# Early weight loads behind x blocks, separate norm sums, smaller score tiles and a second activation buffer in a hybrid decoder layer

### What does this kernel compute?

```python
def reference(x, ...):                       # x: (8, 4096, 1024) float32
    # half-step FFN, D_FF = 2816
    x = x + 0.5 * swiglu_ffn(rmsnorm(x, ffn1_norm), ffn1_w_in, ffn1_w_out)
    # parallel gated mixing: one projection to conv (2048), q (1024), k, v (256 each), two gates
    h = rmsnorm(x, mix_norm)
    u_conv, q, k, v, g_conv, g_attn = jnp.split(h @ w_in, idx, axis=-1)
    a = conformer_conv(u_conv, ...)          # GLU, depthwise conv of width 31, layernorm, silu, projection
    b = sliding_window_gqa(q, k, v, ...)     # 16 query heads of 64, 4 kv heads, window 128, bias, sinks
    merged = jax.nn.sigmoid(g_conv) * a + jax.nn.sigmoid(g_attn) * b
    x = x + merged @ w_out
    x = x + 0.5 * swiglu_ffn(rmsnorm(x, ffn2_norm), ffn2_w_in, ffn2_w_out)
    return x
```

### Which lines change?

The first 16 norms keep their sums, means and reciprocal roots in 64-byte places of their own instead of four to a place. The first weight piece is asked for once x block 0 has landed, the second once block 2 has, and the other four of the first quarter once block 3 is scaled; before, the first had no such condition and the others waited for block 3's landing. The larger score tiles of 128 keys are cut into two of 64, and the scheduler's cost of a score group is set from 0.57 to 0.47. The last tile's transposed load has a second buffer and is issued one tile earlier than before; the second FFN uses its transposed buffers in another order. The very last store is made in two halves. In the second quarter of each FFN, the weight loads wait for the first tile's whole up-projection instead of its first chunk (for the second FFN).

```diff
--- before.py
+++ after.py
@@ -431,7 +431,7 @@
     xM = [buf("xM%d" % i, [0, 4, 108, 8, 12][i], [D], F32) for i in range(5)]
     wM = [buf("wM%d" % i, 8 + 4 * i, [KC, 256], BF16) for i in range(8)]
     wO = [buf("wO%d" % i, 40 + 4 * i, [2, D], BF16) for i in range(4)]
-    cact = buf("cact", 56, [KC, T], BF16)
+    cacts = [buf("cact%d" % i, [56, 88][i], [KC, T], BF16) for i in range(2)]
     mg = buf("mg", 64, [KC, T], BF16)
 
     sm = 214
@@ -541,13 +541,18 @@
         dve(lambda e: e.tensor_scalar_mul(out=qkg.t[:, 1:2], in0=qkg.t[:, 1:2], scalar1=8.0), [qkg.v()], [qkg.v()], 2)
 
     norm_n = [0]
-
-    def norm_block(xblk, gain, xn_out, junk, use_pool):
-
-        k = norm_n[0] % 16
-        norm_n[0] += 1
-        s_, m_, r_ = ssb[k // 4], msb[k // 4], rsb[k // 4]
-        c = slice(k % 4, k % 4 + 1)
+    first_sums = [[buf("fs%d_%d" % (i, j), 206 + 0.1875 * i + 0.0625 * j, [4], F32) for j in range(3)] for i in range(16)]
+
+    def norm_block(xblk, gain, xn_out, junk, use_pool, own=None):
+
+        if own is None:
+            k = norm_n[0] % 16
+            norm_n[0] += 1
+            s_, m_, r_ = ssb[k // 4], msb[k // 4], rsb[k // 4]
+            c = slice(k % 4, k % 4 + 1)
+        else:
+            s_, m_, r_ = first_sums[own]
+            c = slice(0, 1)
         act(junk.v(), xblk.v(), AF.Square, D, accum=s_.v(c))
         if use_pool:
             pool(lambda e: e.tensor_scalar(out=m_.t[:, c], in0=s_.t[:, c], scalar1=1.0 / D, scalar2=EPS,
@@ -557,7 +562,7 @@
         else:
             act(m_.v(c), s_.v(c), AF.Ln, 1, bias=EPS, scale=1.0 / D)
             act(r_.v(c), m_.v(c), AF.Exp, 1, scale=-0.5)
-        dve(lambda e: e.scalar_tensor_tensor(out=xn_out.t[:], in0=xblk.t[:], scalar=r_.t[:, c], in1=gain.t[:],
+        return dve(lambda e: e.scalar_tensor_tensor(out=xn_out.t[:], in0=xblk.t[:], scalar=r_.t[:, c], in1=gain.t[:],
                                              op0=ALU.mult, op1=ALU.mult),
             [xblk.v(), r_.v(c), gain.v()], [xn_out.v()], D)
 
@@ -570,7 +575,7 @@
         cnt = [0]
         slot_of = {}
         slots = list(range(NSLOT)) if first_norm else [0, 1, 5, 8, 9, 10, 4, 2, 3, 6, 7]
-        hs = hA if first_norm else [hA[1], hA[2], hA[3], hA[0]]
+        hs = hA if first_norm else [hA[3], hA[1], hA[0], hA[2]]
         hidr = Ring(hid if first_norm else [hid[2], hid[1], hid[0]])
         tfAr = Ring(tfA if first_norm else [tfA[2], tfA[3], tfA[0], tfA[1]])
         xnAr = Ring(xnA)
@@ -597,11 +602,13 @@
                 r0 = (4 * s + i) * T
                 load_tr("hA%d" % i, hs[i], xn_src, r0, [("xn3", r0 // 128 + tb) for tb in range(4)])
 
+        normed = [None]
+
         def make_h_pe(i):
 
             for tb in range(4):
                 xn = xnAr.next()
-                norm_block(xb[4 * i + tb], gA, xn, junkA, True)
+                normed[0] = norm_block(xb[4 * i + tb], gA, xn, junkA, True, own=4 * i + tb)
                 for q in range(2):
                     b = bank()
                     mm([PS(b)], lambda b=b, xn=xn, q=q: [
@@ -665,6 +672,11 @@
             for tb in range(4):
                 r0 = (4 * s + i) * T + tb * 128
                 xt = xb[4 * i + tb]
+                if xn_dst is None and (s, i, tb) == (1, 3, 3):
+                    for hf in range(2):
+                        c = slice(512 * hf, 512 * hf + 512)
+                        dma("sp", "x%d" % (12 + hf), x_dst[r0:r0 + 128, c], xt.t[:, c], [xt.v(c)], [(dst_tok, r0 // 128, hf)], 128 * D * 2)
+                    continue
                 dma("sp", "x%d" % (4 * i + tb), x_dst[r0:r0 + 128, :], xt.t[:], [xt.v()], [(dst_tok, r0 // 128)], 128 * D * 4)
                 if xn_dst is not None:
                     k = xnAr.n % 4
@@ -679,15 +691,16 @@
             for f in range(f0, f1):
                 slot(f)
             got = load_x(0, 0)
-            w = [load_up(f0)]
-            for f in range(f0 + 1, f1):
-                w.append(load_up(f, got[-1:]))
+            w = [load_up(f0, got[:1]), load_up(f0 + 1, got[2:3])]
             load_x(0, 1)
+            make_h_pe(0)
+            for f in range(f0 + 2, f1):
+                w.append(load_up(f, [normed[0]]))
             load_x(0, 2, w[1:2])
             got = load_x(0, 3, w[3:4])
             for f in range(f0, f1):
                 load_dn(f, got[-1:])
-            done = set()
+            done = {0}
             for d in range(f1 + 3):
                 for i in range(4):
                     if i <= d and i not in done:
@@ -723,9 +736,9 @@
                     up(i, f0, f0 + 1, hd)
                     if s == 0 and q == 0:
                         load_x(0, i, [last[0]])
-                        if i == 0:
-                            hold = [last[0]]
                     up(i, f0 + 1, f1, hd, 1)
+                    if s == 0 and q == 0 and i == 0:
+                        hold = [last[0]]
                     if pend is not None:
                         pend()
 
@@ -973,8 +986,10 @@
                 out = []
                 for hf in range(lo, 2) if 0 in which else ():
                     for i in range(2):
-                        out.append((ps[:, bf(i), 256 * hf:256 * hf + 256], kn.t[64 * i:64 * i + 64, p, keys[hf], :],
-                                    qn.t[64 * i:64 * i + 64, 4 * p:4 * p + 4, q0 + 64 * hf:q0 + 64 * hf + 64], True, True))
+                        for r in range(2):
+                            out.append((ps[64 * r:64 * r + 64, bf(i), 256 * hf:256 * hf + 256],
+                                        kn.t[64 * i:64 * i + 64, p, keys[hf], 64 * r:64 * r + 64],
+                                        qn.t[64 * i:64 * i + 64, 4 * p:4 * p + 4, q0 + 64 * hf:q0 + 64 * hf + 64], True, True))
                 for i in range(2) if 1 in which else ():
                     for r in rows:
                         out.append((ps[64 * r:64 * r + 64, bf(2 + i), 0:256],
@@ -987,7 +1002,7 @@
                 mm([PS(b4[0])], lambda f=scores: f([0]), kv + [qv], 0.33, tag="scores")
                 last_s = mm([PS(b4[1])], lambda f=scores: f([1]), kv + [qv], 0.33, tag="scores")
             else:
-                last_s = mm([PS(b4[0])], lambda f=scores: f([0, 1]), kv + [qv], 0.57, tag="scores")
+                last_s = mm([PS(b4[0])], lambda f=scores: f([0, 1]), kv + [qv], 0.47, tag="scores")
             e_, p_ = etr.next(), ptr.next()
             for i in range(2):
                 c = slice(256 * lo, T)
@@ -1035,7 +1050,7 @@
                     out=ov.ap, in0=v.ap, in1=dv.ap, op=ALU.mult), [PS(bo, hf), dv], [ov], 256, tag="o")
 
     def merge(t, fcs):
-        o = ob[t % 2]
+        o, cact = ob[t % 2], cacts[t == NT - 1]
         for fc in fcs:
             sgs = []
             for j in range(2):
@@ -1084,7 +1099,7 @@
         dma("pool", "wO%d" % j, wO[j].v().ap, wo_d[j].rearrange("p (k n) -> p k n", n=D), [], [wO[j].v()], 128 * 2048 * 4, after=[m_])
 
     def load_cact(t):
-        load_tr("cact", cact, cact_d, t * T, [("cact", t // 4, r) for r in range(16)], tag="cact")
+        load_tr("cact%d" % (t == NT - 1), cacts[t == NT - 1], cact_d, t * T, [("cact", t // 4, r) for r in range(16)], tag="cact")
 
     for j in range(2):
         load_m(j)
@@ -1099,8 +1114,10 @@
     for t in range(NT + 1):
         if 1 < t + 1 < NT:
             load_hm(t + 1)
-        if t > 1:
+        if 1 < t < NT:
             load_cact(t - 1)
+        if t == NT - 1:
+            load_cact(t)
         if t == NT - 1:
             for n in range(4):
                 att(t, n)
```

### What does the profiler show before the change?

How to read it: one execution, slowest core, us unless ns; L and a number is a source line. 1 busy time by engine, 2 the same in 40 slices (tenths; PEclk the granted TensorE clock), 3 DMA queues, 4 the chain that set the end, 5 groups by cost and what they waited for, 6 DMA issues and landing times.

```text
span 3006.7 us, 43200 instructions; the slowest of 8 cores (2992.2 to 3006.7 us)
## 1 busy us (share of the span) xinstructions
PE 2947.8 (98%) x15416; PEld 1361.3 (45%) x15416; DVE 1243.7 (41%) x1815; ACT 828.6 (28%) x1503; POOL 737.5 (25%) x734
## 2 busy tenths in 40 slices
PE   6999999999999999999999999998999999999998
PEld 3444444444444545454444444443444444444443
DVE  4323345433345232756455555562333333223333
ACT  4111123211113222514766555542110111111110
POOL 3100012100003434487455554452000000000000
PEclk9999999999999999999999999999999999999999
DMA  7514149513137677967945554699442149332102
GB/s 183 87 30 71 31 107 249 111 23 59 17 98 203 154 167 169 227 126 212 198 134 131 146 149 145 166 224 201 137 73 43 22 84 226 77 64 36 18 1 112
DMA packets 330159, 353.67 MB, mean 118 GB/s; under 512 B 228320, under 2 KB 230368, under 8 KB 329952
## 3 DMA queue, kind: packets, MB, share of 16 engines
q1 hardware_dynamic: 294816, 252.30, 29.8%
q0 software_dynamic: 35136, 98.62, 20.7%
HBM read 294.27 MB, written 117.44 MB: 137 GB/s over the span
## 4 chain that ended last, share of the span: by engine, by line
PE 94%; DMA 3%; SPq 1%; ACT 1%; issue 1%; DVE 0%; POOL 0%; DVEq 0%; ACTq 0%; POOLq 0%
PE ps L480 94%; DMA x<-x 1%; DMA sg<-sig_s 1%; SPq L516 1%; DMA z_s<-zfm 1%; SPq L519 0%; DMA hB<-xn 0%; DMA wup<-w1u 0%; DMA zsh<-z_s 0%; ACT tfM L504 0%; DVE sg L1050 0%; ACT rs L504 0%; ACT sq L504 0%; POOL mg L1053 0%; DVE tfM L1026 0%
## 5 line engine op out<-in xcount | busy, mean ns | idle before, releaser
L480 PE MATMUL ps<-hA,wup 128*128 128x512 bf16 x5632 | 1229.5, 380 | 11.5 <-DVE sg L1050 9.9
L480 PEld LDWEIGHTS ps<-hA,wup 128*128 128x128 bf16 x5632 | 551.4, 98 | 679.4 <-issue 19.6
L647 DVE TENSOR_TENSOR hid<-ps,tfA 128x512 bf16<-128x512 f32 x346 | 238.8, 691 | 895.5 <-PE ps L480 878.9
L504 ACT ACTIVATE tfA<-ps 128x512 f32<-128x512 f32 x352 | 209.9, 597 | 1448.3 <-PE ps L480 1448.3
L480 PE MATMUL ps<-wdn,hid 128*128 128x512 bf16 x2768 | 604.9, 379 | 0.0
L661 DVE SCALAR_TENSOR_TENSOR x<-ps,x 128x512 f32<-128x512 f32 x512 | 351.6, 690 | 230.6 <-PE ps L480 230.3
L480 PEld LDWEIGHTS ps<-wdn,hid 128*128 128x128 bf16 x2768 | 270.9, 98 | 326.5
L480 PE MATMUL ps<-hB,wG 128*128 128x512 bf16 x1024 | 229.0, 379 | 0.3 <-DMA hB<-xn 0.3
L480 PE MATMUL ps<-hB,wS 128*128 128x512 bf16 x1024 | 224.4, 379 | 0.0
L504 ACT ACTIVATE tfB<-ps 128x512 f32<-128x512 f32 x192 | 112.0, 595 | 303.2 <-PE ps L480 279.8
L805 POOL TENSOR_TENSOR toep<-kk,cmask_t 128x1536 bf16<-128x1536 bf16 x64 | 174.4, 2747 | 58.8 <-PE ps L480 54.1
(11 more groups left out here) (82 smaller groups left out, 2006.7 us busy)
## 6 DMA issues: line engine op xcount, KB each, us to landing
x<-x SPq DMA_DIRECT2D x96, 512.0 KB, 7.7
sig_s<-tfB SPq DMA_DIRECT2D x128, 256.0 KB, 4.5
sg<-sig_s SPq DMA_DIRECT2D x128, 256.0 KB, 3.0
wup<-w1u POOLq DMA_DIRECT2D x44, 512.0 KB, 7.0
wup<-w2u POOLq DMA_DIRECT2D x44, 512.0 KB, 6.9
xM<-x SPq DMA_DIRECT2D x32, 512.0 KB, 5.4
x<-xM SPq DMA_DIRECT2D x32, 512.0 KB, 4.6
out<-x SPq DMA_DIRECT2D x32, 512.0 KB, 3.2
```

The costliest lines, as they stand in the source:

```text
L480: inst = e.matmul(o, l, r, start=st, stop=sp)
L504: return e.activation(**kw)
L647: dve(lambda e, v=PS(bb), tf=tf, hv=hv: e.tensor_tensor(out=hv.ap, in0=v.ap, in1=tf.t[:], op=ALU.mult), [PS(bb), tf.v()], [hv], T)
```

### How fast was the old version?

| quantity | value |
|---|---|
| median of 3 runs | 3004.8 us |
| profiled execution | 3008.23 us, span 3006.7 us on its slowest core |
| spans of the 8 cores | 2992.2 to 3006.7 us, granted clock 0.996 to 0.999 |
| TensorE busy | 2947.8 us, 98% of the span |
| VectorE, ScalarE, GpSimd busy | 1243.7, 828.6, 737.5 us |
| chain that ended last | TensorE 94%, DMA 3% |
| TensorE waiting for the scaled x blocks (VectorE, line 560) | 23.6 us, 5 times, longest 11.5 |
| TensorE waiting for the gated merge (VectorE, line 1050) | 9.9 us, once |
| TensorE waiting for anything else | at most 4.0 us each |

### What happened to the run time?

Change in run time: -0.5%.

The changed kernel took 2989.13 us (median of 5 runs, 2986.82 to 2992.07); the kernel before took 3004.8 us beside it (median of three runs, 3001.68 to 3005.66). In some runs of most kernels the cores of one die show a lower granted clock and the time is longer, up to 3600 us; the times, ratios and medians from here on leave those runs out. The ratio is 0.995, with a 95% interval of 0.9937 to 0.9964. The spans of the eight cores in the profiled execution are 2977.9 to 2987.5 us, against 2992.2 to 3006.7 us before.

What follows compares the result with a forecast made beforehand. TensorE, busy for 98% of the span, was taken to bound the kernel. Savings of 3 (start) + 4 (scores) + 6 + 1 (end of mixing) + 0.5 (store) = 14.5 us gave 2990 us, range 2981 to 3001 us.

Steps and rivals of the forecast that it cites:

- start: At the kernel's start, weight loads wait for the fourth block's scaling; first up matmul about 2.7 us earlier, gain 3 us.
- score tiles: In the attention scores, all 64x64 tiles save one form switch: net 0.08 us in each of 48 groups, 4 us.
- end of the mixing stage, idle time and clock: From 2034 to 2068 us, early transposed load and later weight loads save 6 of 10.4 idle us and 1 of clock.
- last store in two halves: At the kernel's end, the halved last store gives 0.5 us.
- this gain should be kept: At the start, later x blocks wait for the second weight piece, now asked for earlier, so the 3 us stay.
- The way to the other side: Loads bunch in the two stage changes, TensorE waits 10 us more, clock drops once more: 3012 us; chance of slower 0.06.

### Why was the prediction right?

**The outcome.** Forecast were 2990 us and a faster kernel; 2989.13 us was measured against 3004.8 us, a ratio of 0.995 with an interval of 0.9937 to 0.9964. The largest part of the gain comes from the end of the mixing stage. There TensorE waited for the attention's output and for the product of the gates, and with a second buffer for the last transposed load, its earlier issue and later weight loads these waits are nearly gone: from 1995 to 2110 us they were 3.1 to 13.0 us in sum on the eight cores before, 5.2 on the median core, and after the change 0 on six cores, 0.5 and 2.9 us on two. On the median core the stretch from the last k projection to the last x update fell from 1069.2 to 1061.5 us; with this part of the change alone in the old kernel it fell to 1062.4 us. The smaller score tiles made nearly as much, the new start the least.

**The sum, term by term, on the median core.** The last column compares spans of the median core over all timed executions (2996.2 us before).

| term | forecast | whole change, by stage | that part alone, by stage | that part alone, span over all executions |
|---|---|---|---|---|
| start | 3 | 2.5 | 3.3 | 2.4 |
| score tiles | 4 | 2.6 (attention stage) | 4.2 (3.4 in the attention stage) | 4.6 |
| end of the mixing stage, idle time and clock | 7 | 7.7 (with the last tiles' scores) | 6.8 | 5.4 |
| last store in two halves | 0.5 | 0.5 | not tried alone | not tried alone |
| sum | 14.5 | 13.9 (with 0.6 between the stages) | | 12.4 without the store; 14.4 for the whole change |

**Luck in the size of the end.** The forecast took 6 us of idle time and 1 us of clock from one 34 us window of the slowest core, where TensorE stood idle for 10.4 us at a granted clock of 0.93. That step missed for the kernel as a whole: only two of the eight cores had that idle time there, a third had 4.6 us and the other five at most 1.7. On those two cores a wait of 9.9 and 9.3 us for a late gate load made it, and the clock cost more than was forecast: on core 3 it stood at 0.50 (1.2 GHz) for 3 us behind the wait, and 16 matmuls took 6.28 us instead of 3.62. On the median core 5.2 us of other, shorter waits went instead: 1.7 us for the attention's output on every core, which the forecast did not name, and 1.4 to 3.6 us for the merge. The sum of the two kinds came out near the forecast's 7. Nor did the slowest core gain more than the others: it lies 4.5 to 5.5 us above the median core before (median of the executions) and 5.7 us after.

**The start.** The forecast took 2.7 us from GpSimd's burst of five weight loads, which had held up the fourth block's reciprocal root from about 21 to 23.71, and said the gain would be kept because the second weight piece was asked for earlier. The total came out, the way to it did not. On the median core the root ran 5.7 us earlier (21.9 to 16.2) and the first up-projection 4.5 us earlier (26.6 to 22.2), more than 2.7, as the fourth block was also squared 3.1 us earlier (17.1 to 14.0). Then part was given back: the ninth and tenth x blocks, which wait for the second weight piece, were squared at 36.6 and 42.0 us against 36.5 and 41.3 before, with the DMA engines' share near 1.0 all this time. With this part alone the first x update came 3.3 us earlier, the median core's span was 2.4 us shorter, and the time of the slowest core did not move (ratio 0.9998, 0.9984 to 1.0012). So "this gain should be kept" was a step that missed, and an underestimate of the first start made up for it.

**The score tiles.** The matmuls of queries and keys ran on tiles of 64x128 and 64x64; the change cuts the first into two of 64x64 each. The forecast was that the switch of tile form costs 0.12 us and that 64x64 matmuls run at 0.13 us per four. Both fit what was seen: a full group went from 0.56 to 0.45 us in the changed kernel, and also with the new tiles alone and the order of operations unchanged; where the group stood right behind other 64x64 matmuls, so that two changes of form went, it was 0.23 us. The Trainium skill, TensorEngine Tiling (Array Packing), Key Properties, says that a change of tiling mode drains TensorE, while another tile of the same mode does not; the 0.11 us for one change here and 0.23 us for two agree. At 48 full groups 0.11 us is 5.3 us, and four or five groups behind 64x64 matmuls add about 1 us. Of this 4.2 us were kept with this part alone by the stages (3.4 in the attention stage, 0.8 behind it) and 4.6 by the span; TensorE was busy 0.3 to 2.4 us less on seven of eight cores between 1500 and 1910 us. The forecast's 4 us counted 0.08 us per group and no such idle time: a size too small by 0.03 us and a loss left out, which nearly cancel.

**The end, taken apart.** The stretch takes 1068.4 us with the score tiles alone, 1066.0 with the later weight loads and no second buffer, 1063.9 with the buffer and no later loads, and 1061.5 with both. So in the changed kernel the buffer is worth 4.5 us and the later loads 2.4, and the two add up. In the old kernel the buffer alone gives 5.6 us and the later loads on top 1.2; by the span over all executions it is 2.8 and 2.4 us there, and 4.3 and 3.0 us when one of them is taken out of the changed kernel. One execution of eight cores does not fix the split better than that. What each part does shows more sharply. Without either of them, in three kernels, all 24 cores waited 1.4 us or more for the merge, up to 11.3 us, and the slowest gate load took 17.1 to 25.1 us to land. With one of them or both, in five kernels, the waits for the merge are at most 2.9 us on any of the 40 cores, and the slowest gate load took 14.2 to 18.8 us. The long wait is not on every core without the parts, though: with the score tiles alone no core waited more than 4.0 us. The wait of 1.7 us for the attention's output went from all 32 cores with the second buffer and stayed on all 32 without it. With the buffer alone the last transposed load of the convolution's output was issued at 1957 to 1964 us instead of 2015 to 2020, and the 16 matmuls that read it now fill that wait. The same edit also changed the order of the second FFN's transposed buffers; what that does by itself was not tried. The Trainium skill, Trainium Kernel Development and Optimization, Key Constraints, has it that DMAs issued from SyncE's, ScalarE's and GpSimd's queues share the same 16 DMA engines and interleave. The runs agree: with only the weight loads on GpSimd's queue moved later, the median landing of the gate loads on SyncE's queue went from 13.0 to 14.9 us on the eight cores to 7.7 to 11.6.

**The way to the other side.** The forecast's 3012 us for late transfers that bunch elsewhere does not follow from its terms: 10 us of waits on top of 2990 give 3000 us, and only with the savings lost too would it be over 3010. The changed kernel's slowest run took 2992.07 us.

**What stays open.** The parts alone add up to 12.4 us of the median core's span, with 0.5 for the store 12.9, against 14.4 measured together. Executions of one kernel differ by 1 to 2 us in this number, so no run here tells an interaction from chance. The scheduler's cost of a score group, which the score tiles alone left as it was, and the halved store were not tried by themselves. The timed ratios of the single parts (0.9991, 0.9983, 0.9998) have intervals of about 0.0012 to either side and show only the end part as clear of no change.

### What carries over to other kernels?

Where a stage change crowds the DMA engines, list the transfers that TensorE waits for and ask for each as early as a buffer allows, and hold back the loads that are needed last; here that was worth 5 to 7 of 14 us. An earlier load also gives the scheduler work to put where TensorE waits for something else. An earlier first matmul is worth only what the next needed transfer allows: ask which load ends the following wait before counting the gain. Group small matmuls by tile form, as each change of form between neighbours cost about 0.1 us. Read a wait on all cores before counting it: the longest one stood on two of eight.

### What did the runs show of the hardware?

- Twelve 64x64-tile matmuls of 256 columns took 0.45 us, less than four of 64x128 and four of 64x64 (0.56 us), in a row and with nothing else changed.
- From 2000 to 2110 us, with the DMA share at 0.80 to 1.05 before and up to 1.04 after, the slowest 256 KB gate load took 17 to 25 us to land before and 15.5 to 18 us after, where the median of such loads over the whole kernel before is 3.0 us. TensorE can be busy all of that time (34.00 of 34 us) if what it needs was asked for earlier.
- Behind a wait of 9.9 us the granted clock stood at 0.50 (1.2 GHz) for 3 us, and 16 matmuls took 6.28 us instead of 3.62.
- At the start the second weight piece took 7.54 us from issue to landing before and 10.35 us after, where it was issued 5.9 us earlier, with the DMA share at 0.93 to 1.06 both times: about half of what the earlier issue gained was lost in the landing.
